# Sparse attention heads in pairs with feature-major output, and mixer tiles readied between the items

## The diff under test

The items go by pairs of heads: for each pair and each query block, first the one head, then the other. The transposed weights of a pair are kept in `ptdT`, key block by key block. The value matmuls of a pair run together, once per pair: a 64-column value block is stationary in one half of the array's columns for each head, and the weights of all later query blocks stream, up to 512 columns, so that the output is feature-major. The reciprocal row sums are spread over rows (`sum_rows`), transposed (`factor_rows`) and multiplied in (`sparse_out`). Tiles 0 to 3 of the mixer (the other heads) are transposed and split between items (`SB_TILE`), and the pairs' tiles 4 to 6 too; only pair 3 (tile 7) comes behind the items. `mixer_out(0)`, `mixer_high(0)` and `mixer_low(0)` go. Group 16's last three sums move behind the last pair's output, its turn moves from output chunk 0 to chunk 1, and `sum_group(17)`, which VectorE does in the chunk of that turn, moves with it.

```diff
-DSA_TURN = {11: 14, 23: 15}
+DSA_TURN = {12: 14, 24: 15}
-OUT_TURN = {0: 16}
+OUT_TURN = {1: 16}
+MIX_TILES = (0, 1, 4, 2, 5, 3, 6, 7)
+SB_TILE = {4: 0, 6: 1, 16: 2, 20: 3}
+R_TILE = {10: 0, 18: 1, 26: 2}
...
 # TensorE
-            def dsa_values(i):
-                h, q = i // 4, i % 4
-                pe.wait_ge(dpt_rd[i % 2], i // 2 + 1)
-                if q == 0 and h >= 2:
-                    pe.wait_ge(do_rd, h - 1)
-                for c in range(q + 1):
-                    last = mm(ps[:, 2 + 5 * (h % 2), q * HD:q * HD + HD], ptdT[:, i % 2, c * P:c * P + P],
-                              T0[:, c, DSV:DSV + HD], start=(c == 0), stop=(c == q))
-                last.then_inc(dpv_rd, 1)
+            def dsa_values(p, cs):
+                if cs[0] == 0:
+                    for e in range(2):
+                        pe.wait_ge(dpt_rd[e], 4 * p + 4)
+                    if p >= 2:
+                        pe.wait_ge(do_rd, p - 1)
+                for c in cs:
+                    for e in range(2):
+                        last = mm(ps[e * HD:e * HD + HD, 2 + 5 * (p % 2), c * P:SEQ], T0[:, c, DSV:DSV + HD],
+                                  ptdT[:, p % 2, e, 4 * c:3 * c + 4, :].rearrange("p b n -> p (b n)"),
+                                  start=(c == 0), stop=(c == 3), skip_group_check=True)
+                if cs[-1] == 3:
+                    last.then_inc(dpv_rd, 1)
...
-                if i >= 1:
-                    dsa_values(i - 1)
+                if i >= 8 and i % 8 < 3:
+                    dsa_values(i // 8 - 1, ((0,), (1,), (2, 3))[i % 8])
+                if i in SB_TILE:
+                    sb_tile(SB_TILE[i])
+                if i in R_TILE:
+                    factor_rows(R_TILE[i])
...
-            dsa_values(NS - 1)
+            factor_rows(3)
+            dsa_values(3, (0, 1, 2, 3))
...
-            pe.wait_ge(do_rd, NH)
-            mixer_out(0, T0)
             out_product(0, 0, NC1 + 10)
 # VectorE
-            def dsa_out(h):
-                dve.wait_ge(dpv_rd, 4 * h + 4)
-                link(V.reciprocal(rinv[:, 4 * h:4 * h + 4], rsum[:, 4 * h:4 * h + 4]))
-                V.tensor_tensor(T0[:, :, 512 + h * HD:512 + h * HD + HD],
-                                ps[:, 2 + 5 * (h % 2), 0:256].rearrange("p (t d) -> p t d", t=4),
-                                rinv[:, 4 * h:4 * h + 4].unsqueeze(2).to_broadcast([P, 4, HD]), ALU.mult).then_inc(do_rd, 1)
+            def sb_tile_low(k):
+                dve.wait_ge(ao_hi, mixed(k))
+                hi, lo = mix_home(k)
+                V.tensor_tensor(lo, ps[:, 3, :], hi.bitcast(F32), ALU.subtract).then_inc(ao_lo, 1)
+
+            def sum_rows(p):
+                dve.wait_ge(dp_rd, 8 * p + 8)
+                if p:
+                    dve.wait_ge(aoT, mixed(3 + p))
+                link(V.reciprocal(rinv[:, 8 * p:8 * p + 8], rsum[:, 8 * p:8 * p + 8]))
+                V.tensor_copy(rows_of.rearrange("p (i d) -> p i d", d=HD),
+                              rinv[:, 8 * p:8 * p + 8].unsqueeze(2).to_broadcast([P, 8, HD])).then_inc(rows_rd, 1)
+
+            def sparse_out(p):
+                dve.wait_ge(dpv_rd, p + 1)
+                dve.wait_ge(fac_copied, p + 1)
+                V.tensor_tensor(tmp[:, p % 2], ps[:, 2 + 5 * (p % 2), :], tmp[:, p % 2], ALU.mult).then_inc(do_rd, 1)
+
+            def sparse_low(p):
+                dve.wait_ge(ao_hi, mixed(4 + p))
+                hi, lo = mix_home(4 + p)
+                V.tensor_tensor(lo, tmp[:, p % 2], hi.bitcast(F32), ALU.subtract).then_inc(ao_lo, 1)
...
-                if 13 <= i < 21:
-                    sum_step(15, i - 13)
-                if i >= 25:
-                    sum_step(16, i - 25)
-            sum_step(16, 7)
-            dsa_out(NH - 1)
+                if 14 <= i < 22:
+                    sum_step(15, i - 14)
+                if i >= 27:
+                    sum_step(16, i - 27)
+            sum_rows(3)
+            sparse_out(3)
+            sparse_low(3)
+            for kt in range(5, KT):
+                sum_step(16, kt)
...
-            mixer_low(0)
             out_steps(0, 0, NC1 + 10)
```

More of the change, by code:

```diff
@@ L210, in program @@
         kdd = s2("kdd", [P, TT, 2, HD])
+        mixH, mixL = overlay([("mixH", [P, 3, SEQ], F32R), ("mixL", [P, 3, SEQ], F32R)])
         score = s2("score", [P, 3, SEQ])
@@ L213, in program @@
         ptd = s2("ptd", [P, 2, SEQ])
-        ge, = overlay([("ge", [P, 4, 256], F32)])
-        ptdT = s2("ptdT", [P, 2, SEQ])
         Mk = s2("Mk", [P, 3, SEQ], BF16)
@@ L222, in program @@
         cnt = s2("cnt", [P, 3, 2])
+        ptdT, = overlay([("ptdT", [P, 2, 2, 13, P], F32)])
+        ge = s2("ge", [P, 4, 256])
         rot, = overlay([("rot", [P, 4, SEQ], F32)])
@@ L327, in program @@
         aoT, ao_hi, ao_lo = sem("aoT"), sem("ao_hi"), sem("ao_lo")
+        rows_rd, fac_copied = sem("rows_rd"), sem("factor_copied")
         ln_mean, ln_d, ln_sq, ln_var, ln_rs, ln_t = [sem(n) for n in (
@@ L465, in added, with mix_home, mixed, turned_item @@
         def added(g):
-            return ps[:, 3, 256:260] if 14 <= g <= 15 else modp[:, 0:4]
+            return ps[:, 3, 256:260] if 14 <= g <= 15 else (X[:, 2, 0:4] if g == 16 else modp[:, 0:4])
+        rows_of = kid[:, :, :, :].rearrange("p t e d -> p (t e d)")
+        def mix_home(k):
+            if k < 4:
+                slot = (3, 5, 6, 7)[k]
+                return uH[:, slot], uL[:, slot]
+            return (uH[:, 0], uL[:, 0]) if k == 7 else (mixH[:, k - 4], mixL[:, k - 4])
+        def mixed(k):
+            return MIX_TILES.index(k) + 1
+        def turned_item(i):
+            p, q, e = i // 8, i // 2 % 4, i % 2
+            return ptdT[:, p % 2, e, q:4 * q + 1:3, :]
+        def on_vector(i):
+            return i // 2 % 2 == 0
         def sums_bank(g):
@@ L817, in between, with product @@
                     input_tile(15)
-            def product(n, a, nk, u0, xh, xl, w_hi, w_lo, turn=None, k0=0, first=True, done=True, ready=u_lo, near=None, ends=None, mid=None):
+            def product(n, a, nk, u0, xh, xl, w_hi, w_lo, turn=None, k0=0, first=True, done=True, ready=u_lo, near=None, ends=None, mid=None, tiles=None):
                 pe.wait_ge(lo_done, n + 1)
@@ L828, in product @@
                 for i, (m, k) in enumerate(steps):
-                    o = acc[:, 2 * (a % 2) + m, :]
+                    o, first_k, last_k = acc[:, 2 * (a % 2) + m, :], k == 0, k == nk - 1
                     if i == nk and turn is not None:
@@ L839, in product @@
                         pe.wait_ge(ready, u0 + k + 1)
+                    if tiles is not None:
+                        k = tiles[k]
+                    x_h, x_l = mix_home(k) if tiles is not None else (xh[:, k0 + k], xl[:, k0 + k])
                     h, l = w_hi[n % 2][:, k, m * P:m * P + P], w_lo[n % 2][:, k, m * P:m * P + P]
-                    mm(o, h, xh[:, k0 + k], start=(first and k == 0), stop=False)
-                    mm(o, h, xl[:, k0 + k], start=False, stop=False)
-                    last = mm(o, l, xh[:, k0 + k], start=False, stop=(done and k == nk - 1))
+                    mm(o, h, x_h, start=(first and first_k), stop=False)
+                    mm(o, h, x_l, start=False, stop=False)
+                    last = mm(o, l, x_h, start=False, stop=(done and last_k))
                     if i == nk - 1 and ends is not None:
@@ L1195, in dsa_scores @@
             def dsa_scores(i):
-                h, q = i // 4, i % 4
+                p, q, e = i // 8, i // 2 % 4, i % 2
                 w = (q + 1) * P
                 if i % 8 == 0:
-                    pe.wait_ge(job_lo, 8 + 2 + h // 2)
+                    pe.wait_ge(job_lo, 10 + p)
                 if i >= 3:
                     pe.wait_ge(dp_rd, i - 2)
-                o, sl = ps[:, 4 + i % 3, 0:w], 4 * ((h // 2) % 2)
+                o, sl = ps[:, 4 + i % 3, 0:w], 4 * (p % 2)
                 q_h, q_l = uH[:, sl, q * P:q * P + P], uL[:, sl, q * P:q * P + P]
-                k_h, k_l = uH[:, 1 + h % 2, 0:w], uL[:, 1 + h % 2, 0:w]
+                k_h, k_l = uH[:, 1 + e, 0:w], uL[:, 1 + e, 0:w]
                 mm(o, q_h, k_h, start=True, stop=False)
@@ L1210, in dsa_turn @@
             def dsa_turn(i):
-                q = i % 4
+                q = i // 2 % 4
                 pe.wait_ge(dp_rd, i + 1)
@@ L1217, in dsa_turn, with sb_tile, factor_rows @@
                 last.then_inc(dt_rd, 1)
-            def dsa_values(i):
-                h, q = i // 4, i % 4
-                pe.wait_ge(dpt_rd[i % 2], i // 2 + 1)
-                if q == 0 and h >= 2:
-                    pe.wait_ge(do_rd, h - 1)
-                for c in range(q + 1):
-                    last = mm(ps[:, 2 + 5 * (h % 2), q * HD:q * HD + HD], ptdT[:, i % 2, c * P:c * P + P],
-                              T0[:, c, DSV:DSV + HD], start=(c == 0), stop=(c == q))
-                last.then_inc(dpv_rd, 1)
+            def dsa_values(p, cs):
[11 more added lines that the diff above has]
```

(103 more changed lines are left out.)

## The computation

```python
def dsa_attention(q, k, v, q_idx, k_idx, w_idx):      # 8 heads of 64, one shared k and v
    ...
    def block(args):                                  # 128 queries
        ...
        _, sel = lax.top_k(score, topk)               # 128 keys for each query
        valid = sel <= qpos[None, :, None]
        s = jnp.einsum('bqhd,bqkd->bhqk', qb, kg, preferred_element_type=F32) * d ** -0.5
        s = jnp.where(valid[:, None], s, -jnp.inf)
        p = jax.nn.softmax(s, axis=-1)
        return jnp.einsum('bhqk,bqkd->bqhd', p.astype(vg.dtype), vg)

def even_mixer(h, cos, sin, w_in, w_out):
    ...
    o = jnp.concatenate([o_sb.reshape(b, s, SB_W), o_dsa.reshape(b, s, DSA_W)], axis=-1)
    return o @ w_out

# second_block
x = layer_norm_2(ALPHA * x + (1.0 + g_m) * y, ln_mix_g[i], ln_mix_b[i])
```

## Where the time went without the edit

| what | value |
|---|---|
| median of 3 runs | 1762.8 us (1760.67 to 1763.5) |
| the profiled execution | 1767.19 us |
| its span on the core | 1765.5 us |
| PE busy | 1662.8 us, 94% of the span |
| PEld busy | 1370.4 us, 78% |
| DVE busy | 1009.1 us, 57% |
| ACT busy | 658.6 us, 37% |
| POOL busy | 322.9 us, 18% |
| mean granted TensorE clock | 0.972 of full |

### Profiler output for the unedited kernel

How to read it: one execution, slowest core, us unless ns; L and a number is a source line. 1 busy time by engine, 2 the same in 40 slices (tenths; PEclk the granted TensorE clock), 3 DMA queues, 4 the chain that set the end, 5 groups by cost and what they waited for, 6 DMA issues and landing times.

```text
span 1765.5 us, 22789 instructions
## 1 busy us (share of the span) xinstructions
PE 1662.8 (94%) x8951; PEld 1370.4 (78%) x8957; DVE 1009.1 (57%) x1435; ACT 658.6 (37%) x887; POOL 322.9 (18%) x250
## 2 busy tenths in 40 slices
PE   4999999999898998999999999899979899999999
PEld 3897787888776886788887887777757688888887
DVE  3568898777878658533333345757576733333243
ACT  4323465432354424423332223434463533333121
POOL 0000000000000003788885011224301100000011
PEclk8999999999999999999999999999989999999999
DMA  7645300352210323565564323221102133332321
GB/s 270 216 144 190 97 1 1 116 177 85 95 52 21 96 93 100 165 184 179 184 189 161 113 86 95 73 72 48 49 25 72 51 116 95 95 95 89 130 88 48
DMA packets 145605, 187.93 MB, mean 106 GB/s; under 512 B 7053, under 2 KB 104565, under 8 KB 145524
## 3 DMA queue, kind: packets, MB, share of 16 engines
q1 hardware_dynamic: 145524, 186.82, 32.9%
HBM read 184.70 MB, written 2.10 MB: 106 GB/s over the span
## 4 chain that ended last, share of the span: by engine, by line
PE 64%; DVE 13%; POOL 9%; issue 6%; DMA 4%; ACT 3%; SPq 1%; another core or an unknown queue 0%; POOLq 0%; DVEq 0%; ACTq 0%
PE ps L841 7%; PE ps L843 7%; PE ps L842 7%; POOL mraw L628 4%; POOL msum L635 4%; DMA mraw<-in_w_mod_dram 3%; PE ps L1349 2%; PE ps L1351 2%; PE ps L1350 2%; PE ps L1346 2%; PE ps L1342 2%; PE ps L1343 2%; PE ps L1405 2%; PE ps L1407 2%; PE ps L1406 2%
## 5 line engine op out<-in xcount | busy, mean ns | idle before, releaser
L1537 ACT ACTIVATE whi<-wraw 128x2048 fp32r<-128x2048 f32 x71 | 135.8, 1913 | 305.0 <-PE ps L843 210.2
L2052 DVE TENSOR_TENSOR wlo<-wraw,whi 128x2048 fp32r<-128x2048 f32 x64 | 148.2, 2316 | 152.9 <-ACT whi L1537 152.7
L2808 DVE TENSOR_TENSOR wlo<-wraw,whi 128x2048 fp32r<-128x2048 f32 x22 | 51.5, 2341 | 203.4 <-ACT whi L1901 203.4
L1342 PE MATMUL ps<-uH,whi 128*128 128x512 f32 x352 | 141.2, 401 | 9.8 <-ACT uH L1869 8.3
L1343 PE MATMUL ps<-uH,wlo 128*128 128x512 f32 x352 | 139.7, 397 | 0.0
L841 PE MATMUL ps<-hH,whi 128*128 128x512 f32 x352 | 139.1, 395 | 0.0
L843 PE MATMUL ps<-hH,wlo 128*128 128x512 f32 x352 | 137.8, 391 | 0.0
L842 PE MATMUL ps<-hL,whi 128*128 128x512 f32 x352 | 137.7, 391 | 0.0
L1350 PE MATMUL ps<-uL,whi 128*128 128x512 f32 x352 | 136.9, 389 | 0.0
L1349 PE MATMUL ps<-uH,whi 128*128 128x512 f32 x352 | 136.9, 389 | 0.0
L1351 PE MATMUL ps<-uH,wlo 128*128 128x512 f32 x352 | 136.9, 389 | 0.0
(11 more groups left out here) (500 smaller groups left out, 3839.7 us busy)
## 6 DMA issues: line engine op xcount, KB each, us to landing
mraw<-in_w_mod_dram SPq DMA_DIRECT2D x104, 512.0 KB, 3.8
wraw<-in_w_gate_dram SPq DMA_DIRECT2D x22, 1024.0 KB, 5.3
wraw<-in_w_up_dram SPq DMA_DIRECT2D x22, 1024.0 KB, 5.4
wraw<-in_w_down_dram SPq DMA_DIRECT2D x16, 1024.0 KB, 5.2
wraw<-in_w_in_dram SPq DMA_DIRECT2D x11, 1024.0 KB, 5.5
mfirst<-in_w_mod_dram SPq DMA_DIRECT2D x16, 512.0 KB, 7.6
wraw<-in_w_in_even_dram SPq DMA_DIRECT2D x8, 1024.0 KB, 6.3
wraw<-in_w_in_odd_dram SPq DMA_DIRECT2D x16, 512.0 KB, 4.5
```

Of the source, the lines that this page charges most:

```text
L1342: mm(o[m], w_[0][m][:, k], uH[:, k], start=(k == 0), stop=False)
L2052: V.tensor_tensor(wlo[:, n % 2, :], wraw[:, n % 2, :], whi[:, n % 2, :].bitcast(F32), ALU.subtract).then_inc(lo_done, 1)
```

## On the chip

| kernel | median, us | range, runs | profiled execution, us | its span, us |
|---|---|---|---|---|
| before | 1762.74 | 1760.67 to 1764.1, 6 | 1767.19 | 1765.5 |
| after | 1788.6 | 1785.0 to 1794.05, 6 | 1786.27 | 1784.5 |

The account below looks back on a forecast made before the run. Bound by TensorE's serial tail between items and output product, then by the layer norm's helpers: 1762.8 - 5.5 (earlier product) + 8.1 (later moments) + 1 (clock) = 1766.4, say 1766.5 us, range 1758 to 1773.

Parts of the forecast that it names:

- the product would start 5.5 us earlier: Output product after the items: with the transposes behind the items gone, its start was put some 5.5 us earlier.
- the tail of 6.63 us: Between last value matmuls and output product: TensorE's wait for the last head's scaling plus eight mixer tile transposes, 632.75 to 639.38.
- the items as even, give or take 4 us: Sparse items: TensorE's lost weight loads against VectorE's added 512-wide operations, fewer head scalings and more waits; net even, ±4 us.
- more in-order waits on ScalarE: Inside the items: VectorE would wait more often in order on ScalarE; named without a size of its own.
- the values would come as one burst 1 to 3 us later than before: End of the items: the last pair's values come together, perhaps 1 to 3 us after the earlier 631.25.
- the moments would come 8.1 us later: Output product: group-17 sums moved to the second chunk delay the near-mean shift from 671.23 to about 679.3, reaching the end whole.
- the clock would cost 1 us more: After the idle time before the moments: a lower TensorE clock adds perhaps 1 us.
- the other side: Items: overlapping half-array matmuls save 8 us more than VectorE's additions cost, kernel near 1758 us; chance of over 0.2% faster 0.25.
- the same sum: Whole kernel: 1762.8 - 5.5 + 8.1 + 1 = 1766.4 us, from earlier product, later moments and lower clock.

## Afterwards

### Why the prediction was wrong

The main cause: the changed kernel's items make VectorE, ScalarE and TensorE wait for each other in program order. From the first item's transposes to the output product they take 75.3 us instead of 62.1, which is 13.2 of the 19.0 us between the two profiled executions. TensorE stands idle for 20.2 us of it instead of 4.6, while the engines' busy times change little (TensorE 55.1 against 57.5 us, VectorE 43.9 against 44.4, ScalarE 32.8 against 30.3). With the exchanges between ScalarE and VectorE put one or two items apart, and mixer tile 3, group 15's turn and pair 2's factors one to three items later, the same operations took 67.1 us there, and 0.82% of the kernel's 1.52% came back. The second cause is the modulation turn that moved to the second output chunk, 6.7 us in the profiles; with it put back into the first chunk too, 1.17% came back.

- **That the product would start 5.5 us earlier.** It started 11.7 us later in the profiled executions. The prediction took the tail of 6.63 us off the path, rightly, and it gave the items as even, give or take 4 us. This is the step that failed: up to the end of the last value matmuls the items took 54.2 us before (577.07 to 631.25) and take 75.3 us now, 21.1 us more, and the tail behind them (631.25 to 639.13) gave its 7.9 back. Their price was set by counting operations against busy time, and that count was not the matter: over items and tail together VectorE is no busier than before. The prediction named "more in-order waits on ScalarE" and put no time on them. A time could have been had by following program order: each pair's output goes ScalarE, VectorE, ScalarE, VectorE, and each step stood in the same item as the one it waits for, behind an exponential that itself waits for the maximum of the step before. The trace after shows it as about 1.3 us of VectorE's idle time per step, six times, as items of some 3 us (the maxima of items 13 to 15 start at 596.55, 599.47 and 602.60, where maxima of the same widths were followed by the next after 1.4 to 2.0 and 1.6 to 2.6 us before), and as one wait of TensorE of 5.2 us.
- **That the values would come as one burst 1 to 3 us later than before.** The burst and its factors took 5.2 us at half the clock, and they started only at 645.6 us: three of group 16's sums, one with a DMA wait of 1.1 us, stood between the last maximum and the reciprocal rows that TensorE waited for. TensorE had idled for 7.2 of the 9 us before that, and the granted clock over the burst was 0.53. The last values ended some 19.6 us later than before, not 1 to 3.
- **That the moments would come 8.1 us later, relative to the product, because the turn brings group 17's sums ahead of the shift by the near mean, and that the clock would cost 1 us more.** The profile gave 6.7 and 1.1 us. With the turn alone moved in the kernel before, the kernel took 0.41% (7.2 us) longer; with the turn put back in the changed kernel, 0.44% (7.8 us) came back. The mechanism was right and its size nearly so.
- **That the other side would come through half-array matmuls overlapping.** They do overlap, and it did not help. TensorE's busy time in the value matmuls fell from 21.7 to 12.6 us, but the items follow the chain from scores to maximum to exponential to transposes, and over the stage TensorE was busy for 2.4 us less and idle for 15.6 us more.

Direction right, size wrong by a factor of seven: 3.8 us forecast over the median of before, some 26 us measured. The direction came from the turn alone: without its 8.1 and 1 us the same sum gives 1757.3 us, a gain, while the changed kernel with only the turn put back took 1783.4 us, 1.08% more than the kernel before. For the rest of the change the direction was wrong, too. With both causes mended in one kernel some 6 us of loss remain, with the items 5.7 us longer than before; whether these are waits or the work itself stays open, and the change had not become an advantage in any run here.

### What to carry to other kernels

Work that is put into a pipelined loop is not priced by its busy time: follow each engine's program order, and where an operation waits for another engine's operation of the same iteration, add that whole round trip to the iteration, on every engine that stands behind it. Set producer and consumer an iteration or two apart; here that, with three other steps moved later, took 8.2 us off the stage in the traces and 0.82% off the kernel. And when a slot in a schedule moves, ask what hangs on it: the turn carried eight sums with two DMA waits along with it, ahead of the step that the layer norm waits for.

### What the runs showed of the hardware

Two value matmuls in the two column halves of the array run at the same time. One matmul of 512 columns over the full array, in the kernel before (timeline; each fp32 matmul shows as two passes):

```profile
669.16 1.13 PE L1260 MATMUL ps<-sqs,onesD 128*128 128x512 f32 x2 [1.60 <-DVE sqs L2708]
```

and two matmuls of 512 columns, four passes, two for each half, in the changed kernel:

```profile
590.51 1.08 PE L1255 MATMUL ps<-ptdT,T 128*64 128x512 f32 x4
```

Twice the passes in the same time, at a granted clock of 1.00 over both stretches. Four passes of 592 to 643 ns one behind the other would not fit into 1.08 us, and two of them start together (source view of that line from 590.50 to 590.56; shortest, median and longest in ns, first and last start):

```profile
L1255 PE MATMUL ps<-ptdT,T x2: 643/643/643, 590.5 to 590.5; 128*64 128x512 f32 x2
```

The Trainium skill, "TensorEngine Tiling (Array Packing)", section "Key Properties", says that different tiles can execute weight loads and matmuls in parallel; for the matmuls the trace agrees, with its 1.08 against 1.13 us.

Equal code ran at unequal granted clocks. The profiled executions of the changed kernel and of that with the turn put back, with the same items, had 0.89 and 0.82 over them and took 75.3 and 79.4 us, with TensorE busy for 55.1 and 58.7 us. Behind waits of 2 to 3 us the clock was near the lower of its two levels (1.2 GHz): 0.53 over the last factors and values of the changed kernel, and 0.50 from 620.00 to 622.40, behind its wait of 5.2 us. The six runs of the changed kernel span 9 us, those of the kernel before in the same comparison 3.4 us; whether the clock makes this spread was not measured run by run.
